# First merge gate row computed inside the first attention unit, and the merge stage's gate rows issued one step ahead

## The diff under test

The product of gate row 0 is taken out of the merge stage. Its first half is computed between the second and third scores of the first attention unit, its second half after the fourth, in place of 18 filler matmuls; ACT copies it raw into two tiles, it is stored to memory, and it is loaded again at the end of attention, when its sigmoid is applied in place. In the merge stage the order of products was gate 0, branch 0, gate 1, branch 1, and so on to gate 7, branch 7; it is now gate 1, branch 0, gate 2, branch 1, and so on to gate 7, branch 6, branch 7. The two buffers change roles: gates go to `acc[0]`, branches to `acc[1]`, except the last branch. The splitting and loading of the weights follow the new order.

```diff
@@ -228,6 +207,7 @@
     pt_hi = sb("pt_hi", B + 70656, [P, NKB, HALF], f32r)
     pt_lo = sb("pt_lo", B + 80896, [P, NKB, HALF], f32r)
 
+    gb_part = [sb(f"gb_part{h}", (B + 70656, B + 80896)[h], [P, HALF]) for h in range(2)]
     crow = [sb("crow0", B + 16384, [P, D_MODEL]), sb("crow1", B + 32768, [P, D_MODEL])]
     csig = [sg[1], sb("csig1", B + 36864, [P, D_MODEL])]
     wg1 = [sb(f"wg1_{s}", B + 20480 + 4096 * s, [P, D_MODEL]) for s in range(3)]
@@ -280,6 +260,7 @@
     in_rest = D["mod_rest"]
     t1_d = nc.dram_tensor("t1_scratch", [KC, P, SEQ], f32).ap()
     ga_d = nc.dram_tensor("ga_scratch", [KC, P, SEQ], f32).ap()
+    gb_d = nc.dram_tensor("gb_scratch", [P, SEQ], f32).ap()
     x1_d = nc.dram_tensor("x1_scratch", [KC, P, SEQ], f32).ap()
     g_d = nc.dram_tensor("ffn_row_scratch", [FC, P, SEQ], f32).ap()
 
@@ -311,7 +292,7 @@
             "o_sum": ("z_hi_s", KC), "o_scaled": ("z_lo_s", KC), "o_half": ("sq_last", 2), "o_total": ("mg_hi", KC),
             "o_cols": ("mg_lo", KC), "o_add": ("x1_half", 1), "o_rcp": ("x1_part", 1), "dn_half": ("st_root", 2), "o_last": ("row_sig", 2),
             "fn_loaded": ("ctx_loaded", 16), "x1_loaded": ("late_loaded", 32), "row_copied": ("kw_hi_s", 2), "st_rstd": ("sq_pair", KC - 1), "st_full": ("sq_columns", 1),
-            "st_diag": ("vc_s", 2), "st_spread": ("mask_b", 2), "st_sum": ("k_lo_s", 1),
+            "sg_again": ("q_cos", KC), "st_diag": ("vc_s", 2), "st_spread": ("mask_b", 2), "st_sum": ("k_lo_s", 1),
         }
         S.update({name: S[over] for name, (over, _) in LATER.items()})
         AT = {name: count for name, (_, count) in LATER.items()}
@@ -568,20 +549,34 @@
...
+            load_w(col(w_in, COL_GB, 0), W_S4)
+            load_w(col(w_in, COL_GB, 1), W_S4 + 1)
+            load_w(col(w_oa, 0, 0), W_S4 + 2)
+            slot_read(sp, A_S4)
+            for h in range(2):
+                sp.dma_start(gb_d[:, HALF * h:HALF * (h + 1)], gb_part[h][:, :]).then_inc(ga_stored[h], 16)
+            load_w(col(w_in, COL_GB, 2), W_S4 + 3)
+            sp.wait_ge(S["o_read"], N_KV * XT)
+            for e in range(2):
+                sp.wait_ge(t1_stored[e], 16 * KC // 2)
+                sp.wait_ge(ga_stored[e], 16 * (KC - 1))
+            sp.dma_start(sg[0][:, :], gb_d).then_inc(sg_loaded[0], 16)
+            load_t1(0, 0)
+            load_w(col(w_oa, 0, 1), W_S4 + 4)
+            load_t1(1, 1)
...
@@ -845,7 +840,7 @@
 
             def part_of_merge(part):
 
-                n0, a0 = W_S4 + part // 2, A_Q + 6 + part // 2
+                n0, a0 = W_S4 + 1 + part // 2, A_Q + 7 + part // 2
                 s = n0 % 2
                 if part % 2 == 0:
                     pool.wait_ge(w_loaded[s], 16 * (n0 // 2 + 1))
@@ -859,6 +854,8 @@
                 if isinstance(u, int) and u < N_KV:
                     pool.wait_ge(S["q_rope"], Q_PER_KV * (u + 1))
                 split_queries(n, kh, u)
+                if isinstance(u, int) and u == 0:
+                    split_w(W_S4, last_use=A_Q + 6)
                 if before:
                     finish(*before)
                 if isinstance(u, int) and u in (1, 2, 3, 2 * XT - 1):
@@ -866,9 +863,10 @@
 
             units(pool, step, finish)
 
-            with pool.Fori(0, KC) as i:
-                split_w(W_S4 + 2, last_use=A_S4, per=2, i=i)
+            with pool.Fori(0, KC - 1) as i:
                 split_w(W_S4 + 3, last_use=A_S4 + 1, per=2, i=i)
+                split_w(W_S4 + 4, last_use=A_S4 + 2, per=2, i=i)
+            split_w(W_S4 + 17, last_use=A_S4 + 15)
 
             def add_square(m):
 
@@ -1180,6 +1178,8 @@
                 if j >= nb:
                     return
                 t = block_base(n, u) + j
+                if j == 2 and isinstance(u, int) and u == 0:
+                    slot_read(pe, A_S4)
                 if j == 0 and isinstance(u, int) and u == 0:
                     slot_read(pe, A_Q + 6)
                     slot_read(pe, A_Q + 7)
@@ -1231,10 +1231,14 @@
                 if before:
                     for j in range(3):
                         flip(*before, j)
+                else:
+                    weights(W_S4)
+                    slot_free(A_S4)
+                    half(A_S4, W_S4, 0, hx_hi, hx_lo)
                 score(n, kh, u, 2)
                 score(n, kh, u, 3)
                 if not before:
-                    keep_running(acc[0], 18)
+                    half(A_S4, W_S4, 1, hx_hi, hx_lo).then_inc(S["acc_full"], 1)
                 if before:
                     flip_and_weigh(*before)
 
@@ -1242,11 +1246,12 @@
 
 
             pe.wait_ge(S["o_read"], N_KV * XT)
-            product(A_S4, W_S4, hx_hi, hx_lo)
-            product(A_S4 + 1, W_S4 + 1, y_hi, y_lo, paced="z_lo_s")
-            with pe.Fori(1, KC) as i:
-                product(A_S4, W_S4, hx_hi, hx_lo, per=2, i=i)
-                product(A_S4 + 1, W_S4 + 1, y_hi, y_lo, per=2, i=i)
+            product(A_S4 + 1, W_S4 + 1, hx_hi, hx_lo)
+            product(A_S4 + 2, W_S4 + 2, y_hi, y_lo, paced="z_lo_s")
+            with pe.Fori(1, KC - 1) as i:
+                product(A_S4 + 1, W_S4 + 1, hx_hi, hx_lo, per=2, i=i)
+                product(A_S4 + 2, W_S4 + 2, y_hi, y_lo, per=2, i=i)
+            product(A_S4 + 15, W_S4 + 15, y_hi, y_lo)
 
             weights(W_S5)
             slot_free(A_S5)
@@ -1626,12 +1631,17 @@
             def high_row(c):
                 act_of(r_hi[c][:, :], Y[:, c, :], ACT.Copy).then_inc(S["y_hi_s"], 1)
 
-            def merge_gate(a0, m, s, before):
-                full(act, a0, 2, m)
-                if before is not None:
-                    act.wait_ge(*before)
-                act_of(sg[s][:, :], acc[1][:, :], ACT.Sigmoid).then_inc(acc_read[1], 1)
+            def merge_gate(m, s, before):
+                full(act, A_S4 - 1, 2, m)
+                act.wait_ge(*before)
+                act_of(sg[s][:, :], acc[0][:, :], ACT.Sigmoid).then_inc(acc_read[0], 1)
+            def first_merge_gate():
+                full(act, A_S4)
+                act.wait_ge(S["q_rope"], N_HEADS)
+                act_of(gb_part[0][:, :], acc[1][:, 0:HALF], ACT.Copy)
+                act_of(gb_part[1][:, :], acc[1][:, HALF:SEQ], ACT.Copy).then_inc(acc_read[1], 1)
 
             gate_sigmoid(KC - 1, 0)
             gate_sigmoid(KC - 1, 1)
@@ -1717,6 +1727,9 @@
                     act.wait_ge(S["o_full"], u)
                 else:
                     act.wait_ge(S["k_lo_s"], 1)
+                if isinstance(u, int) and u == 2 and j == 0:
+                    for h in range(2):
+                        act.wait_ge(ga_stored[h], 16 * (KC - 1))
                 act_of(pt_hi[:, kb, :], pt_bank(j), ACT.Copy).then_inc(S["pt_hi_s"], 1)
 
             def sink_exp(n, kh, u):
@@ -1753,6 +1766,8 @@
                 norm_heads(n, kh, u)
                 if before:
                     out_block(*before)
+                else:
+                    first_merge_gate()
 
             units(act, attention, lambda n, kh, u: ([high_block(n, kh, u, j) for j in range(NKB)], out_block(n, kh, u)))
 
@@ -1780,21 +1795,22 @@
             row_again(0)
             for j in range(3, 6):
                 load_g1(j)
-            merge_gate(A_S4, 0, 0, None)
+            act.wait_ge(sg_loaded[0], 16 * KC // 2)
+            act_of(sg[0][:, :], sg[0][:, :], ACT.Sigmoid).then_inc(S["sg_again"], 1)
             for j in range(6, 14):
                 load_g1(j)
-            merge_gate(A_S4, 1, 1, (S["row_silu"], 1))
+            merge_gate(1, 1, (S["row_silu"], 1))
             for j in range(14, 22):
                 load_g1(j)
-            merge_gate(A_S4, 2, 0, (S["merged"], 1))
+            merge_gate(2, 0, (S["merged"], 1))
             for j in range(22, EARLY_SUMS):
                 load_g1(j)
-            merge_gate(A_S4, 3, 1, (S["merged"], 2))
+            merge_gate(3, 1, (S["merged"], 2))
             with act.Fori(2, KC // 2) as i:
                 for s in range(2):
-                    merge_gate(A_S4, 2 * i + s, s, (S["merged"], 2 * i + s - 1))
-            full(act, A_S4 + 14)
+                    merge_gate(2 * i + s, s, (S["merged"], 2 * i + s - 1))
+            full(act, A_S4 + 13)
             for c in range(KC):
                 act.wait_ge(S["merged"], c + 1)
                 high(hx_hi, yq, "mg_hi", c)
@@ -2377,10 +2393,15 @@
                 low(y_lo, yq, y_hi, "z_hi_s", "z_lo_s", c)
 
             def merge(m, s, i=0):
-                slot_read(dve, A_S4 + 2 * s, 4, i)
-                full(dve, A_S4 + 2 * s + 1, 4, i)
-                v.tensor_tensor(sg[s][:, :], acc[0][:, :], sg[s][:, :], mult).then_inc(acc_read[0], 1)
-                slot_read(dve, A_S4 + 2 * s + 1, 4, i)
+                last = isinstance(m, int) and m == KC - 1
+                if isinstance(m, int) and m == 0:
+                    dve.wait_ge(S["sg_again"], AT["sg_again"] + 1)
+                else:
+                    slot_read(dve, A_S4 - 1 + 2 * s, 4, i)
```

(23 more changed lines are left out.)

## The program it belongs to

```python
hx = modulate(rms_norm(x, norm1_w[l]), sh1, sc1)
rx, rgx, qx, kx, vx, gax, gbx = split_cols(hx @ w_in[l])
...
y_ax = windowed_attention(q_lat, k_lat, v_lat, kc_h, vc_h, sink_logit[l]).astype(x.dtype)
...
def merge_branches(y_rnn, y_attn, g_rnn, g_attn, w_o_rnn, w_o_attn, w_out):
    y = jax.nn.sigmoid(g_rnn) * (y_rnn @ w_o_rnn) + jax.nn.sigmoid(g_attn) * (y_attn @ w_o_attn)
    return y @ w_out
...
x = x + g1 * merge_branches(y_rx, y_ax, gax, gbx, w_o_rnn[l], w_o_attn[l], w_out[l])
```

## Where the time went without the edit

| | before |
|---|---|
| median of 3 runs | 1797.08 us (1794.79 to 1799.33) |
| span of the profiled execution, first to last instruction | 1793.2 us |
| mean granted TensorE clock | 0.997 |
| PE busy | 1759.5 us (98%) |
| PEld busy | 1467.8 us (82%) |
| DVE busy | 1217.6 us (68%) |
| ACT busy | 716.4 us (40%) |
| POOL busy | 551.6 us (31%) |

### Profiler output for the unedited kernel

The page is one execution under the profiler, slowest core; times in us unless marked ns, Lnnn a source line. Parts: engine busy times, 40 slices in busy tenths (PEclk is TensorE's granted clock), DMA queues, the critical chain, the costliest instruction groups (busy, mean ns, idle before and its releaser), DMA issues.

```text
span 1793.2 us, 23179 instructions
## 1 busy us (share of the span) xinstructions
PE 1759.5 (98%) x8348; PEld 1467.8 (82%) x8348; DVE 1217.6 (68%) x1377; ACT 716.4 (40%) x918; POOL 551.6 (31%) x261
## 2 busy tenths in 40 slices
PE   7999999999999999999999999999999999999998
PEld 5897888888788789877888878888888888888887
DVE  7978666669516487878217379999989988514425
ACT  5335556566101188840002135444444444302205
POOL 1036666766345476635446710000000000000000
PEclk9999999999999999999999999999999999999999
DMA  9230111111344200057215512222122224523212
GB/s 372 68 112 27 58 60 50 50 50 46 136 149 159 70 1 0 1 178 255 83 58 201 167 43 94 94 82 94 73 82 91 82 84 163 191 97 127 68 36 94
DMA packets 55570, 176.90 MB, mean 99 GB/s; under 512 B 11730, under 2 KB 12114, under 8 KB 54868
## 3 DMA queue, kind: packets, MB, share of 16 engines
q1 hardware_dynamic: 46388, 147.22, 23.2%
q10 hardware_dynamic: 9120, 28.84, 5.0%
HBM read 139.86 MB, written 30.93 MB: 95 GB/s over the span
## 4 chain that ended last, share of the span: by engine, by line
PE 82%; DVE 10%; DMA 4%; issue 2%; ACT 2%; SPq 0%; POOL 0%; ACTq 0%; DVEq 0%; POOLq 0%
PE acc L900 16%; PE acc L901 16%; PE acc L902 16%; PE gp L900 10%; PE gp L901 10%; PE gp L902 10%; DVE wg L2391 2%; PE acc L1196 1%; DMA wg<-in_mod_rest 1%; DVE wgr L2391 1%; DMA wst<-in_w_in 1%; DMA wgr<-in_mod_rest 1%; DVE hx_lo L2254 1%; DVE y_lo L2254 1%; DVE T_lo L2524 0%
## 5 line engine op out<-in xcount | busy, mean ns | idle before, releaser
L900 PE MATMUL acc<-hx_hi,whi_both 128*128 128x512 f32 x672 | 263.0, 391 | 3.4 <-ACT sg L1404 1.5
L901 PE MATMUL acc<-hx_lo,whi_both 128*128 128x512 f32 x672 | 261.9, 390 | 0.0
L902 PE MATMUL acc<-hx_hi,wlo_both 128*128 128x512 f32 x672 | 261.7, 389 | 0.0
L726 POOL TENSOR_TENSOR whi_both<-wst,ones 128x1024 fp32r<-128x1024 f32 x57 | 149.8, 2628 | 258.7 <-PE acc L902 230.2
L728 POOL TENSOR_TENSOR wlo_both<-wst,whi_both 128x1024 fp32r<-128x1024 f32 x57 | 178.3, 3129 | 4.5
L900 PEld LDWEIGHTS acc<-hx_hi,whi_both 128*128 128x128 f32 x672 | 126.2, 188 | 32.9 <-ACT sg L1404 2.7
L902 PEld LDWEIGHTS acc<-hx_hi,wlo_both 128*128 128x128 f32 x672 | 126.2, 188 | 26.6
L901 PEld LDWEIGHTS acc<-hx_lo,whi_both 128*128 128x128 f32 x672 | 126.3, 188 | 25.1
L900 PE MATMUL acc<-T_hi,fac_hi 128*128 128x512 f32 x264 | 102.9, 390 | 0.3 <-DVE fac_lo L2563 0.3
L902 PE MATMUL acc<-T_hi,fac_lo 128*128 128x512 f32 x264 | 102.8, 389 | 0.0
L901 PE MATMUL acc<-T_lo,fac_hi 128*128 128x512 f32 x264 | 102.7, 389 | 0.0
(11 more groups left out here) (385 smaller groups left out, 4647.3 us busy)
## 6 DMA issues: line engine op xcount, KB each, us to landing
wst<-in_w_in SPq DMA_DIRECT2D x43, 512.0 KB, 3.5
wst<-in_w_up SPq DMA_DIRECT2D x26, 512.0 KB, 4.1
wg<-in_mod_rest ACTq DMA_DIRECT2D x24, 512.0 KB, 5.0
ffn_row_scratch<-ca SPq DMA_DIRECT2D x24, 512.0 KB, 2.6
wst<-in_w_down SPq DMA_DIRECT2D x32, 384.0 KB, 3.1
g_in<-ffn_row_scratch SPq DMA_DIRECT2D x24, 512.0 KB, 7.4
wup<-in_w_up SPq DMA_DIRECT2D x22, 512.0 KB, 4.1
wmod<-in_mod_first SPq DMA_DIRECT2D x16, 512.0 KB, 15.3
```

The lines of the kernel that those rows point to most:

```text
L726: nc.gpsimd.tensor_tensor(whi[s][:, 0:kc, :], wst[s][:, 0:kc, :], ones_of(kc), mult).then_inc(S["w_hi"], 1)
L900: mm(out_ap, w_h, x_h, start=first, stop=False)
L901: mm(out_ap, w_h, x_l, start=False, stop=False)
L902: return mm(out_ap, w_l, x_h, start=False, stop=last)
```

## Measured

Change in run time: +1.8%.

| | before | after |
|---|---|---|
| median | 1797.00 us (4 runs, 1794.79 to 1799.33) | 1828.04 us (4 runs, 1826.76 to 1829.61) |
| span of the profiled execution | 1793.2 us | 1826.9 us |
| device time of the profiled execution | not recorded | 1828.64 us |
| mean granted TensorE clock | 0.997 | 0.985 |

The ratio is 1.0175 with a 95% interval of 1.0163 to 1.0186, so the changed kernel is slower by 31.0 us. That lies in the forecast range of 1811 to 1831 us, 6 us above the forecast of 1822.

What follows compares the result with a forecast made beforehand. TensorE bounds the kernel almost everywhere, but held gate sigmoids decide the merge stage: 24.4 us there plus 3.2 in attention is 27.6, taken as 25 because sums run faster. Predicted 1822 us, range 1811 to 1831.

Steps and rivals of the forecast that it cites:

- The first wait: Merge stage: gate 1's sigmoid, held behind g1 loads, stays near 819 us; a lead of about 23 us becomes idle time.
- The second wait: Merge stage: branch product 1 delays merge 1 and the sums; gate 2's sigmoid near 854 us, 24.4 us later.
- Attention: Attention start: moved product adds 10.8 us, replaces 4.2 us of fillers, fills waits of 1.6 and 1.8; net +3.2 us.
- the product that left the stage: Merge stage: one product of sixteen leaves, worth -10.8 us if TensorE never waits.
- The other side: Merge stage: g1 sums run so much faster beside idle TensorE that gates never hold it; 1789.5 us; faster 0.07.

## Afterwards

### Why the prediction was right, and where its sum was off

**The main cause.** One product of 48 matmuls left the merge stage, and each gate product now stands one step ahead, so that the product that takes gate 1's buffer next comes third in the stage and not fifth. But the sigmoid that has to read gate 1 out of that buffer first kept its place in ScalarE's program order, and so did the sigmoid of gate 2. They stand there behind loads of the weight rows for the modulation column g1, fourteen ahead of gate 1's sigmoid and eight more ahead of gate 2's; there are three buffers, and from the fourth on each load waits for VectorE to have summed the row that filled its buffer before. TensorE waited 39.1 us for two such sigmoids, where it had waited 1.5 us in the kernel before. With nothing but the sigmoids of gates 1 to 3 moved ahead in ScalarE's order, the changed kernel took 1786.24 us instead of 1828.04, its waits for gates were gone, and it was faster than the kernel before (1797.69 us beside it, ratio 0.9938, interval 0.9922 to 0.9955).

**The first wait: right.** The prediction said that the sigmoid of gate 1, at 818.07 us before, keeps its time because loads, sums and three buffers stay, so that a product that is ready some 23 us earlier only waits. The sigmoid ran at 820.27 us (the stage started 3.2 us later), and TensorE had waited 22.1 us. With this one sigmoid moved ahead the wait went, and the kernel took 1809.27 us.

**The second wait: right in mechanism, short in size.** It said that branch product 1 now comes behind the held product, that merge 1, in which VectorE multiplies that product by its gate, waits for it, and that the sums and so the sigmoid of gate 2 come later, near 854 us. It came at 861.88, TensorE had waited 17.06 us, and with merge 1 put behind those sums the wait went and the kernel took 1809.79 us. Of the 8 us that were missing, 3.2 are the later start of the stage, which the prediction added elsewhere. Merge 1 started another 1.8 us later (846.00 us against 841 plus 3.2), because the first twelve matmuls of the held gate product ran at a lower clock. And gate 2 came 15.9 us after merge 1 began (861.88 - 846.00), not 13.4: the prediction had taken off 2.6 us because loads would have landed meanwhile, but three buffers hold only three rows. Between merge 1 and gate 2 only one sum ran slowly beside GpSimd's weight split (3.35 us; before, two did, 3.11 and 3.22 us), but the fourth sum waited 3.38 us for its load (0.22 us was the longest such wait before), and merge 1's second operation took 2.24 us instead of 1.23.

**The clock: a term that was missing.** With the sigmoids of gates 1 to 3 moved ahead and no wait for a gate left, the merge stage needs 163.5 us from its first matmul to its last, the changed kernel 207.5. Of the 44.0 us between them 39.1 are waits. The other 4.9 go with the granted clock, which stood at 0.50 and 0.54 behind the two waits, at or near the lower of its two levels (1.2 of 2.4 GHz). Matmuls there started 0.43 us apart and not 0.23; counted from start to start, that costs 2.6 us behind the first wait and 2.3 behind the second. The Trainium skill, on the page "TensorE: Matmul & The Clock Gate", section "Part 1: The HAM clock gate", states that back-to-back matmuls of 512 columns start 426.7 ns apart while the array's clock is at 1.2 GHz. The trace agrees: 821.94, 822.36 and 822.79 us are three starts in a row behind the first wait.

**Attention: right, a little dear.** The moved product was to cost 3.2 us net of the fillers and waits that it replaces. From the first score to the merge stage the changed kernel needs 159.55 us instead of 157.21, so 2.3 us.

**The sum.** Waits +37.6 (39.1 less 1.5), clock +4.9, the product that left the stage -11.4 (163.5 us for fifteen products, 176.4 less 1.5 for sixteen) give +31.1 us in the merge stage; with 2.3 us in attention it is 33.4, against 25 that was forecast and 27.6 before the sums were taken to run faster. The two kernels' traces differ by another 0.3 us in parts that the change doesn't touch, 33.7 us in all. The medians differ by 31.0 us, mostly because the profiled execution of the kernel before was an estimated 2 us faster than its median.

**The other side.** That the sums would run so much faster beside an idle TensorE that no gate is held, for 1789.5 us, did not happen: gate 1 was read 43.1 us after the stage's start (820.27 - 777.21), against 44.1 before (818.07 - 774.00). The five sums behind merge 0 did run faster, 1.22 to 1.23 us each, where two of them had taken 2.87 and 3.23 us beside GpSimd's split; but one of them now waited 3.52 us for its load, where the longest such wait among the five had been 0.78 us, and most of the gain was lost. The sum of its terms was near the truth, though: without the held gates the kernel takes 1786.24 us.

### What to carry to other kernels

When an engine's work is moved one step ahead, look at each reader that frees its buffers, in that reader's own program order: loads that are issued from the same engine and wait for something else hold it as much as work does. A reader whose idle time before was ended by a third engine, and which the bottleneck reached just in time, has no slack; a lead gained ahead of it turns into idle time, and into more where that third engine in turn waits for a later product of the bottleneck. Move the readers ahead together with the work: here the changed kernel lost 31.0 us without that and gained 11.5 us with it (1797.69 less 1786.24), and moving only the first of three left 11.6 us of loss (1809.27 less 1797.69).

### What the runs showed of the hardware

- TensorE's granted clock fell after the engine had begun to work again. With the two waits filled with dummy matmuls but for their ends, it stood at 1.00 in the 5 us behind the first wait (19.81 us of dummies, then 2.50 us idle), and at 0.66 in the 5 us behind the second (14.45 us of dummies, then 2.88 us idle). There the product's first matmuls started 0.23 us apart (860.05, 860.28, 860.51 us), and 0.43 us apart only from the fifth on (860.84, 861.27 us). No run shows that the longer idle time made the difference. In the changed kernel, after 22.1 and 17.1 us of idle time, the first matmuls already ran at the lower clock.
- VectorE's operations with two operands in SBUF took 1.8 and 2.7 times as long where GpSimd was splitting weights (2.24 and 3.35 us against 1.23). In the timeline of the changed kernel:

```profile
846.08 2.34 POOL L721 TENSOR_TENSOR whi_both<-wst,ones 128x1024 fp32r<-128x1024 f32 x1 [6.01 <-PE acc L900]
...
847.26 2.24 DVE L2406 TENSOR_TENSOR yq<-sg,t 128x1024 f32<-128x1024 f32 x1
...
848.50 3.20 POOL L723 TENSOR_TENSOR wlo_both<-wst,whi_both 128x1024 fp32r<-128x1024 f32 x1
...
849.43 3.35 DVE L2412 SCALAR_TENSOR_TENSOR wg<-wg,crow 128x1024 f32<-128x1024 f32 x1
...
852.89 1.23 DVE L2412 SCALAR_TENSOR_TENSOR wg<-wg,crow 128x1024 f32<-128x1024 f32 x1
```

  The same sum takes 3.35 us beside GpSimd and 1.23 us once GpSimd is done. The first operation of the merge, at 846.00, has one operand in PSUM and took 1.23 us beside the same split. The Trainium skill, "SBUF — State Buffer", section "SBUF: two separate sides", says that VectorE and GpSimd share a pair of ports as an exclusive lock: a VectorE operation with two SBUF inputs, against a GpSimd operation that reads SBUF, gets it for its whole length or waits until the other is done. The trace agrees with that: each slowed operation ends 1.1 us after a GpSimd operation does (at 849.50 and 852.78 us, behind 848.42 and 851.70 us), which is about one whole operation's time.
